# Row selection in two halves, and the last team's sums pair by pair

### Which function is being tuned?

```python
def hierarchical_moe(h, p):
    lg = (h @ p["w_rg"]).astype(jnp.float32) + p["b_rg"].astype(jnp.float32)
    ...
    gate = (g_onehot[..., :, None] * (p_top * w_grp)[..., None, :]).reshape(*h.shape[:-1], N_EXPERTS)
    gate = gate.astype(h.dtype)
    y = jnp.zeros_like(h)
    for e in range(N_EXPERTS):
        hid = jax.nn.silu(h @ p["w_e1"][e]) * (h @ p["w_e3"][e])
        y = y + gate[..., e:e + 1] * (hid @ p["w_e2"][e])
    return y
```

### What does the change do?

Before an odd pair's up products, TensorE now does the selection of the next team's rows for the first 512 columns, and behind them that for the other 512. VectorE builds `S` for it in the even pair ahead, and `Sg` after that pair's copy. For the last team, the sums of its first pair (64 rows) are added before the last pair's up products, where two filler products (`warming`) stood; the last pair's results are copied so that its two column halves lie in partitions 0 to 63 and 64 to 127, with the gates copied to the same partitions, and are added at the end.

```diff
+        y_last, WG_last = xg[:, 0:512], xg[0:64, 512:512 + TOK]
...
-            def choose(g):
-                pe.wait_ge(s["chosen"], g + NT)
-                pe.wait_ge(s["weights_ready"], g)
-                pe.wait_ge(s["y_dve"], 2 * g - 1)
-                pe.wait_ge(s["y_act"], 2 * g - 1)
-                rows_done(ROWS, s["rows_full"])
+            def choose(g, c):
+
+                if c == 0:
+                    pe.wait_ge(s["chosen"], g + NT)
+                    pe.wait_ge(s["weights_ready"], g)
+                else:
+                    pe.wait_ge(s["y_dve"], 2 * g - 1)
+                    pe.wait_ge(s["y_act"], 2 * g - 1)
+                rows_done(c, s["rows_full"])
...
+            def add_first_pair():
+
+                pe.wait_ge(s["weights_ready"], TEAMS + 1)
+                pe.wait_ge(s["y_dve"], PAIRS - 1)
+                pe.wait_ge(s["y_act"], PAIRS - 1)
+                for t, cs in SUMS:
+                    f, rows_ = TILES[t]
+                    for c in cs:
+                        r = 64 * c if len(cs) > 1 else 0
+                        mm(PS[r:r + rows_, SUM[t, cs], :], WG[0:64, f:f + rows_], yb[0:64, c, :], start=False, stop=False)
+
+            def add_last_pair():
+
+                pe.wait_ge(s["y_last"], 2)
+                for t, cs in SUMS:
+                    f, rows_ = TILES[t]
+                    for c in cs:
+                        r, k = 64 * c if len(cs) > 1 else 0, slice(64 * c, 64 * c + 64)
+                        ins = mm(PS[r:r + rows_, SUM[t, cs], :], (WG if c else WG_last)[k, f:f + rows_], y_last[k, :], start=False, stop=True)
+                    ins.then_inc(s["sum_full"], 1)
...
-                    pe.wait_ge(s["weights_ready"], TEAMS)
-                    for _ in range(2):
-                        warming(ROWS, 512)
+                    add_first_pair()
+                elif p % 2 == 1:
+                    choose(p // 2 + 1, 0)
...
                 elif p % 2 == 1 and p < PAIRS - 1:
-                    choose(p // 2 + 1)
+                    choose(p // 2 + 1, 1)
...
-            add_team(TEAMS - 1, range(len(SUMS)))
+            add_last_pair()
...
                 fn(WG[:], PS[:, ROWS, 0:TOK], ACT.Copy).then_inc(s["weights_ready"], 1)
+                if g == TEAMS - 1:
+                    act.wait_ge(s["xt_full"], 2 * TEAMS)
+                    fn(WG_last, PS[64:128, ROWS, 0:TOK], ACT.Copy).then_inc(s["weights_ready"], 1)
...
+                if p == PAIRS - 1:
+                    fn(y_last[64:128, :], PS[64:128, Y, :], ACT.Copy).then_inc(s["y_last"], 1)
+                    return
...
+                if p == PAIRS - 1:
+                    V_.tensor_copy(y_last[0:64, :], PS[0:64, Y, :]).then_inc(s["y_last"], 1)
+                    return
...
             for p in range(PAIRS):
-                if p % 2 == 1 and p < PAIRS - 1:
-                    next_team(p // 2 + 1)
                 hidden(p)
                 hid_copy(p)
                 if p == 0:
                     overflow_teams()
+                if p % 2 == 0 and p < PAIRS - 2:
+                    next_places(p // 2 + 1)
                 y_copy(p)
+                if p % 2 == 0 and p < PAIRS - 2:
+                    next_weights(p // 2 + 1)
```

More of the change, by code:

```diff
@@ L533, in build @@
             ov_w ov_chosen ov_gated ov_rows_full ov_rows_ready ov_weights_full ov_weights_ready ov_xt_full ov_xt_ready ov_ab ov_tanh ov_hid ov_ht_full ov_ht_ready ov_y_mm ov_y_dve ov_sum_full
-            ov_added ov_step ov_done stored pe_passed act_step dve_step pool_step dve_moe ov_half last_up_loaded last_down_loaded first_gates""".split()
+            ov_added ov_step ov_done stored pe_passed act_step dve_step pool_step dve_moe ov_half y_last last_up_loaded last_down_loaded first_gates""".split()
         s = {n: sem(n) for n in names}
@@ L1123, in tile_rows, with rows_done @@
                 return mm(PS[:, banks + c, :], S[0:n, t, :], h2[0:n, t, 512 * c:512 * c + 512], start=(t == 0), stop=(t == NT - 1))
[L1125 to L1129, removed]
+            def rows_done(c, full):
+                for t in range(NT):
+                    ins = tile_rows(ROWS, t, c)
+                ins.then_inc(full, 1)
             def choose_first(t, c):
@@ L1276, in add_team @@
                         pe.wait_ge(s["y_act"], 2 * g + 2)
-                    sum_products(n, False, g == TEAMS - 1).then_inc(s["sum_full"], 1)
+                    sum_products(n, False, False).then_inc(s["sum_full"], 1)
+            def add_first_pair():
[15 more added lines that the diff above has]
+                    ins.then_inc(s["sum_full"], 1)
             x_transposes(0, 0)
@@ L1311, in _ @@
                     pe.sem_inc(s["pe_passed"], 1)
-                    rows_done(ROWS, s["ov_rows_full"])
+                    for c in range(2):
+                        rows_done(c, s["ov_rows_full"])
                     pe.wait_ge(s["ov_rows_ready"], 2 * i + 2)
@@ L2121, in y_copy, with next_places, next_weights @@
                 V_.tensor_copy(yb[64 * (p % 2):64 * (p % 2) + 64, 0, :], PS[0:64, Y, :]).then_inc(s["y_dve"], 1)
-            def next_team(g):
+            def next_places(g):
                 dve.wait_ge(s["rows_full"], 2 * g)
+                choose(ridg[:, :, :, g:g + 1], range(NT))
+            def next_weights(g):
                 dve.wait_ge(s["weights_full"], g)
                 dve.wait_ge(s["gated"], g)
-                x = ridg[:, :, :, g:g + 1]
-                choose(x, range(NT))
-                weigh(x)
+                weigh(ridg[:, :, :, g:g + 1])
             def rows_out(n):
```

### What did one profiled run look like?

How to read it: one execution, slowest core, us unless ns; L and a number is a source line. 1 busy time by engine, 2 the same in 40 slices (tenths; PEclk the granted TensorE clock), 3 DMA queues, 4 the chain that set the end, 5 groups by cost and what they waited for, 6 DMA issues and landing times.

```text
span 635.3 us, 9981 instructions
## 1 busy us (share of the span) xinstructions
PE 611.6 (96%) x3746; PEld 378.6 (60%) x3746; DVE 291.2 (46%) x813; ACT 186.6 (29%) x582; POOL 148.7 (23%) x341
## 2 busy tenths in 40 slices
PE   8999999999999999999999999999999999978895
PEld 7888867677456667666677767854443444333341
DVE  3343947757883589772043321685123133132112
ACT  5534224532478445423100101211221221111111
POOL 1596627733584525510000000000000000000000
PEclk9999999999899999999999999999999999989899
DMA  8893553212301343323589990099999999999993
GB/s 285 193 292 113 191 171 100 68 67 85 113 2 33 117 150 100 100 67 100 150 251 401 406 387 24 14 411 401 421 419 420 420 419 419 421 419 419 422 391 98
DMA packets 57715, 150.57 MB, mean 237 GB/s; under 512 B 12352, under 2 KB 40448, under 8 KB 45760
## 3 DMA queue, kind: packets, MB, share of 16 engines
q1 hardware_dynamic: 57664, 149.89, 63.4%
HBM read 147.12 MB, written 2.76 MB: 236 GB/s over the span
## 4 chain that ended last, share of the span: by engine, by line
PE 91%; DVE 3%; DMA 2%; issue 2%; ACT 1%; SPq 0%; DVEq 0%
PE PS L832 28%; PE PS L842 21%; PE PS L1229 10%; PE PS L1123 7%; PE PS L1268 6%; PE PS L1258 5%; PE PS L958 2%; PE PS L915 2%; PE PS L1180 2%; PE PS L983 2%; PE PS L825 1%; PE PS L1025 1%; PE PS L966 1%; DMA W<-in_w_in 1%; PE PS L904 1%
## 5 line engine op out<-in xcount | busy, mean ns | idle before, releaser
L832 PE MATMUL PS<-hT,W 128*128 128x320 f32 x416 | 117.2, 435 | 0.0
L832 PEld LDWEIGHTS PS<-hT,W 128*128 128x128 f32 x416 | 77.5, 190 | 33.4 <-issue 3.8
L1229 PE MATMUL PS<-E,xT 128*32 128x256 f32 (+1 forms) x1088 | 64.5, 390 | 7.7 <-issue 7.4
L1229 PEld LDWEIGHTS PS<-E,xT 128*32 128x32 f32 x1088 | 35.5, 112 | 36.1 <-issue 16.2
L2206 POOL TENSOR_SCALAR means<-sums 128x4 f32<-128x4 f32 (+3 forms) x35 | 7.3, 210 | 188.6 <-ACT junk L1368 187.6
L1123 PE MATMUL PS<-h,S 128*128 128x512 f32 (+1 forms) x96 | 48.2, 625 | 0.3 <-DVE S L1996 0.3
L842 PE MATMUL PS<-W,hT 128*128 128x256 f32 (+5 forms) x256 | 41.7, 353 | 0.0
L1268 PE MATMUL PS<-yb,WG 128*128 128x512 f32 (+1 forms) x96 | 38.5, 609 | 0.8 <-DVE yb L2121 0.8
L842 PEld LDWEIGHTS PS<-W,hT 128*128 128x128 f32 (+1 forms) x256 | 31.5, 163 | 8.4 <-issue 1.3
L842 PE MATMUL PS<-W,mergedT 128*128 128x384 f32 (+3 forms) x192 | 35.7, 381 | 0.0
L832 PE MATMUL PS<-uT,W 128*128 128x320 f32 x128 | 34.6, 432 | 0.0
(11 more groups left out here) (316 smaller groups left out, 985.3 us busy)
## 6 DMA issues: line engine op xcount, KB each, us to landing
E<-in_w_e SPq DMA_DIRECT2D x93, 1024.0 KB, 22.3
W<-in_w_in SPq DMA_DIRECT2D x7, 1536.0 KB, 7.2
W<-in_w_in SPq DMA_DIRECT2D x7, 1024.0 KB, 8.0
W<-in_w_mem_kv SPq DMA_DIRECT2D x4, 1024.0 KB, 6.9
W<-in_w_glu SPq DMA_DIRECT2D x4, 768.0 KB, 7.5
W<-in_w_out SPq DMA_DIRECT2D x2, 1536.0 KB, 14.8
X<-in_x_prompt SPq DMA_DIRECT2D x4, 512.0 KB, 4.8
W<-in_w_o_mem SPq DMA_DIRECT2D x1, 1536.0 KB, 6.7
```

Of the source, the lines that this page charges most:

```text
L832: ins = mm(out[:, 0:TOK], w[:, k, cols:cols + 128], rhs[:, k, :], start=(k == 0), stop=(k == kt - 1))
L1229: ins = mm(PS[r:r + B, AB, 128 * which.start:128 * which.stop], xT[:, k, place_ + B * n:place_ + B * n + B], E13[slot][:, which, k, j::2], ...
```

### How long did it take before?

| what | value |
| --- | --- |
| median of 3 runs | 635.71 us (635.5 to 635.72) |
| profiled execution, time / span | 637.16 us / 635.3 us |
| TensorE (PE) busy | 611.6 us, 96% of the span |
| VectorE (DVE) / ScalarE (ACT) busy | 291.2 us / 186.6 us |
| DMA, mean over the span | 237 GB/s |
| DMA, 500 to 600 us, by slices | about 420 GB/s |

### Did it help?

The kernel now needs 0.73% more time.

The changed kernel took 641.12 us (median of 8 runs, 639.64 to 643.85) beside 636.02 us for the kernel before (8 runs, 635.5 to 638.11): a ratio of the means of 1.0073, 95% interval 1.0051 to 1.0096. It is slower. A second set of runs of the same kernel, on the chip of one of the experiments, gave 1.0087 (1.0069 to 1.0104). The profiled executions took 642.78 us after and 637.16 us before, each more than 1 us above its median.

A forecast was written before the change was run, and what follows sets the result against it. Weight loads were taken as the bound where the change acts; +1.4 + 3.3 - 0.2 - 0.6 = +3.9 us gave a forecast of 639.3 us, between 636.0 and 641.0 us.

The forecast's parts named there:

- The sums lie on the path: Ahead of pair 15: first pair's sums, about 4.4 us plus waiting for copies, replace 1.91 us of fillers, adding 3.3 us.
- The tail: Behind the last copy: sums of half the rows run two at a time, 4.72 us becoming about 2.6; 0.6 us won.
- The idle time moves: Pairs 13 and 14: half the selection fills pair 13's idle time; weights still land at 604.3, idle time moves to pair 14.
- The slow start: Pair 14's up products: low clock moves there, they take about 5.4 us, and the pair ends some 1.4 us later.
- a term of -0.2 us: In the forecast's sum: -0.2 us, entered without a stated place or source.
- The strongest way to the other side: Pair 14: weights land earlier, TensorE keeps its 4 us, and the time ends near 634.3 us; no separate chance given.
- the 2.7 us: Whole change with fillers ahead of pair 14: clock stays at 1.0, time falls about 2.7 us below the changed kernel.

### Why was the prediction right, and where its sizes were off?

The main cause of the loss is the first pair's sums of the last team: they stand on TensorE ahead of the last pair's up products, where there was no idle time to take them up, and cost more there than their going saves at the end. With the sums alone, the kernel was 1.0053 times as long as before (1.0038 to 1.0069), 3.4 us of the 4.6 us that the whole change costs. The smaller part is the slow start of pair 14 behind an idle time that the first half of the selection had moved there: with the selection in halves alone, the kernel took 1.3 us more than before (0.3 to 2.4).

*The sums lie on the path.* The prediction had it that they replace 1.91 us of filler products and add 3.3 us. They added 3.6 us: 5.50 us stand there now, 0.80 us of waiting for the copies and the gaps around them, and 4.70 us of products. With half the rows the sums took as long as the full ones before (4.72 us); the prediction had put them at about 4.4 us, which is the 0.3 us between. The Trainium skill says the same of single products with few rows ("TensorE: Matmul & The Clock Gate", section "Why this matters for your kernels"): what is won comes from tiles that run at the same time. The trace agrees: 4.70 beside 4.72 us for twelve products with half and with all of the rows, and 3.04 us for twelve that ran two at a time.

*The tail.* Here a term was mis-sized: 0.6 us was to be won at the end, and nothing clear of scatter was. From the start of the last sums to the end of the span it took 9.43 us after and 9.53 us before; over all profiles it took 9.43 to 9.75 us in the four with the sums pair by pair, and 9.36 to 9.77 us in the three with the sums as before. The products did run two at a time, in two row groups, 3.04 us instead of 4.72 (the prediction had 2.6), and the copies ended 634.51 + 0.67 - 631.47 = 3.71 us behind the sums' start, where it was 630.52 + 0.60 - 625.77 = 5.35. But the four large stores then came in a bunch. Their times from issue to landing, in the kernel after and then the kernel before, were:

```profile
DMA to landing us min/median/max: 3.0/3.6/4.5
```

```profile
DMA to landing us min/median/max: 2.9/3.1/3.8
```

The issue queue shows the bunch (start us, us from the first start to the last end; all four stores and then the last alone, first in the kernel after, then in the kernel before):

```profile
634.36 2.32 SPq L610 DMA_DIRECT2D out_y_p<-X  x4
635.97 0.71 SPq L610 DMA_DIRECT2D out_y_p<-X  x1
```

```profile
628.66 2.81 SPq L609 DMA_DIRECT2D out_y_p<-X  x4
631.14 0.33 SPq L609 DMA_DIRECT2D out_y_p<-X  x1
```

Before, the four were issued as the copies came, and took about 0.34 us each to issue; the last issue ended 0.35 us behind the last copy. After, they were issued one right behind the other and took up to 0.71 us each; the last issue ended 636.68 - 635.18 = 1.50 us behind the last copy. All four profiles with the new sums show this (0.36 to 0.71 us for an issue, at most 4.5 to 4.8 us to land), and none of the three others does (0.33 to 0.36 us, at most 3.6 to 4.0). Why an issue takes longer in the bunch is not shown. The Trainium skill ("TensorEngine Tiling (Array Packing)", section "PSUM Bottleneck") warns that packing speeds up TensorE and not what empties PSUM. Here the emptying kept up, 1.64 us earlier by the copies' ends, and the stores behind it did not.

*The idle time moves.* The prediction had it that the first half of the selection fills the idle time ahead of pair 13, that pair 14's weights come no earlier, and that the idle time and the low clock go to pair 14. They did: 4.14 us of idle time ahead of pair 14, under loads at 418 GB/s, and the clock at 0.50 behind it. Pair 14's start had been put at 604.3, 14.9 us behind pair 13's by the bytes between their weights, and came at 603.99, 14.90 us behind.

*The slow start.* This term was mis-sized as well: 5.4 us were forecast for pair 14's up products from the 5.46 us of pair 13 before, and 6.51 us were measured (6.35 and 6.58 in two further profiles), so pair 14 ended 2.1 us later instead of 1.4. The 1.3 us (0.3 to 2.4) that the halves alone cost by the times leaves room for both. With fillers that held the clock, the halves alone took 0.999 times before (0.9976 to 1.0003), so the slow start accounts for this loss. In the kernel before, a slow start stood at pair 13, and most of it was taken up by the wait for weights that pair 14 would else have had: its 5.46 us are 1.7 us above the 3.76 us of pair 14, but pair 14 started only 0.4 us later than the 14.9 us behind pair 13 at which its weights came in the five profiles that waited for them (an estimate from these starts). With the sums alone the same place was dearer: 6.50 us, and pair 14 started 1.4 us late. Behind pair 14 there was no wait left to take anything up.

*The sum.* +3.9 us was forecast, and the profiles show 2.11 + 3.64 - 0.05 - 0.10 = +5.6, the medians +5.1, the ratio of the means +4.6 us. The three sizes were off to the same side: about 0.7 us at the slow start, 0.3 us at the sums and 0.5 us at the end. The forecast's sum also holds a term of -0.2 us that is given no source and that no run shows, which makes up the 1.7 us between +3.9 and +5.6; and 635.71 + 3.9 makes 639.6 us, where 639.3 was forecast, without a reason for the difference. The median of 641.12 us lies just above the range's upper end of 641.0; the kernel before, beside it, stood 0.3 us higher than in the runs that the prediction had. So the path was foreseen, and the size came out only roughly. The strongest way to the other side, in which pair 14's weights come early, did not occur.

What is not settled: with the fillers added to the whole change, the profile showed the clock held, but the time fell by 0.4 us only (640.75 beside 641.12 us), and its interval leaves both the 2.7 us and nothing possible. The two sets of the halves alone, with and without fillers, ran on different chips.

### What carries over to other kernels?

Work that is moved into a wait for data can merely move the wait, to the next place where the same data is short, as it did here; the question is whether something behind the new place can take up what the wait brings with it, a low clock above all. Work brought forward from the end is won only where the engine would be idle at its new place: here it replaced 1.91 us by 5.50 us on a path without idle time. At the end of a kernel, follow a gain through copies and stores to the last landing before counting it.

### What did the runs show of the hardware?

Behind an idle time of 4.14 us the granted clock stood at 0.50 for the next 3.9 us, in the kernel before behind 4.01 us at 0.56, and behind 1.09 us it stayed at 1.00. The Trainium skill tells of such a low start in a kernel that waits for loads in every tile ("TensorE: Matmul & The Clock Gate", section "HAM oscillation — how this bites in real kernels"), and the trace agrees: 0.50 behind the wait. Three filler products that cut one idle time of 4.2 us to a last wait of 1.14 us kept up products at 3.83 us that else took 6.58. The price of the low start depended on the place: ahead of pair 13, which had a later wait behind it, about 1.3 us of it was taken up (in the kernel before, 5.46 - 3.76 = 1.7 us of slow products cost 0.4 us; with the sums alone, 6.50 - 3.76 = 2.7 us cost 1.4 us); ahead of pair 14 the whole 6.51 - 3.83 = 2.7 us stood on the path of the profiled execution.

Two products on different halves of the rows started 0.01 us apart in the last sums of the kernel after:

```profile
633.44 0.59 PE L1300 MATMUL PS<-xg 64*128 64x512 f32 x1
633.45 0.59 PE L1300 MATMUL PS<-xg,WG 64*128 64x512 f32 x1
```

Twelve of them took 3.04 us, where twelve on the same rows took 4.70.

VectorE's new order had a price once. Ahead of the first odd pair TensorE waited 2.06 us for `S`, since the overflow tables stand before it:

```profile
436.53 3.04 PE L1124 MATMUL PS<-h,S 128*128 128x512 f32 x6 [2.06 <-DVE S L2027]
```

It cost nothing that shows at the end: TensorE was waiting for weights again from pair 12 on, and with the halves alone and fillers, where this wait stands too, the kernel took 0.999 times before.
